# First projection stage reordered: both index blocks first, heads turned beside the memory keys, page gather after the decode heads' loads

## What was changed

Block 1 is now the second indexer block and block 2 the memory keys. The gate tables' loads and the gate arithmetic are placed in the indexer block. The turnings stand between the matmuls of the memory keys' two tiles, and the last one (the decode rows) at the start of the memory values' first tile. The decode heads (`qi4`, `ktn`) and `pick` are loaded by SyncE within the first stage, into other buffers (`k.sck`, `k.rbias`), and no longer in `select`; the semaphores that `select` waited on for them are gone. Page gather 0 waits for those loads (`heads_in`) as well as for the memory keys' last matmul; gather 1 at the start of `select` waits for nothing. TensorE's wait at the first tile behind block 0, for the copies of the first memory tile's turned rows, is dropped there.

```diff
--- before.py
+++ after.py
@@ -281,10 +281,10 @@
 
 
     MEM_K, MEM_V = -1, -2
-    BLOCKS = [[(C_IQ, 288), (C_I, 8)], [(MEM_K, HW)], [(C_IQ + 288, 296)], [(MEM_V, HW)]]
+    BLOCKS = [[(C_IQ, 288), (C_I, 8)], [(C_IQ + 288, 296)], [(MEM_K, HW)], [(MEM_V, HW)]]
     N_B = len(BLOCKS)
-    GATES, INDEX, LAST = 1, 2, 3
-    PIECES = {0: (4, (0, 14016)), 1: (2, (2368, 6464)), 2: (2, (11648, 14016)), 3: (2, (0, 4096))}
+    INDEX, KEYS, LAST = 1, 2, 3
+    PIECES = {0: (4, (0, 14016)), 1: (2, (2368, 4736)), 2: (2, (8192, 12288)), 3: (2, (0, 4096))}
 
     def __init__(self):
         self.TILES = [(b, t) for b, segs in enumerate(self.BLOCKS) for t in range(N_TILES if segs[0][0] >= 0 else N_MEM // P)]
@@ -356,7 +356,9 @@
     g_turned, g_kept, r_stored, kidx_stored = (
         S("group_turned"), S("group_kept"), S("rot_stored"), k.queue_sems("kidx_stored", 2))
     ix_ord = S("ix_rotary_order")
-    iws_out = S("iws_stored")
+    iws_out, heads_in = S("iws_stored"), S("decode_heads_loaded")
+    k.qi4 = k.sck.rearrange("p u (j n) -> p u j n", n=NS)
+    k.ktn, k.pick = k.rbias[:, 0:NS], k.rbias[:, NS:NS + 16].rearrange("p (s c) -> p s c", s=2)
     (k.pti_in,), (k.wcol_in,), k.pages = k.queue_sems("pti_loaded", 1), k.queue_sems("wcol_loaded", 1), k.queue_sems("pages_loaded", 2)
     ROWS = QT + 3
     with ExitStack() as st:
@@ -429,8 +431,8 @@
 
         def turned_at(m):
 
-            i, v = fp.FIRST[fp.INDEX], fp.FIRST[fp.LAST]
-            return {i + 5: {4: 0, 14: 1}, i + 6: {8: 2, 15: 3}, i + 7: {8: 4}, i + 8: {0: 5}, v: {2: 6, 7: 7, 12: 8}}.get(m, {})
+            i, mk = fp.FIRST[fp.INDEX], fp.FIRST[fp.KEYS]
+            return {mk: {1: 0, 4: 1, 8: 2, 12: 3}, mk + 1: {0: 4, 4: 5, 8: 6, 12: 7}, mk + 2: {0: 8}}.get(m, {})
 
         @block.sync
         def _(sp):
@@ -510,35 +512,54 @@
                     store(n - 3)
             store(QT)
             sp.dma_start(k.pti[:], ins["page_table"].rearrange("(p b) j -> (b j) p", b=2)).then_inc(k.pti_in, 16)
-            sp.wait_ge(done, fp.FIRST[1])
+            stores_landed(fp.FIRST[fp.INDEX])
             sp.wait_ge(normed, ROWS)
-            load_w(2, 0)
-            load_w(2, 1)
-            stores_landed(fp.FIRST[fp.GATES])
             sp.wait_ge(turned, ROWS)
             gates.load(sp)
-            for m in range(fp.FIRST[1], fp.FIRST[2]):
+            sp.wait_ge(done, fp.FIRST[fp.INDEX])
+            load_w(fp.KEYS, 0)
+            load_w(fp.KEYS, 1)
+            first, keys = fp.FIRST[fp.INDEX], fp.FIRST[fp.KEYS]
+            for m in range(first, keys):
                 store(m)
+                if m == first + 3:
+                    load_r(0)
+                    load_r(1)
+                if m == first + 6:
+                    gates.store(sp)
+                if m == first + 7:
+                    load_r(2)
+                    load_r(3)
+            sp.wait_ge(done, keys)
             load_w(fp.LAST, 0)
             load_w(fp.LAST, 1)
-            for m in range(fp.FIRST[2], fp.FIRST[3]):
-                store(m)
-                if m == fp.FIRST[2] + 4:
-                    gates.store(sp)
-                if m > fp.FIRST[2]:
-                    load_r(m - fp.FIRST[2] - 1)
+            sp.dma_start(k.pick[:, :, :], ins["pick"].rearrange("p (s c) -> p s c", s=2)).then_inc(heads_in, 16)
+            load_r(4)
+            load_r(5)
+            store(keys)
+            load_r(6)
+            load_r(7)
             load_r(QT)
             for s in range(DEC_B):
                 sp.dma_start(k.iws[s, :, :].rearrange("h t -> t h"),
                              k.proj[SEQ + DEC_T * s:SEQ + DEC_T * (s + 1), C_IW:C_MQ]).then_inc(iws_out, 16)
-            for m in range(fp.FIRST[3], fp.ALL):
-                store(m)
+            store(keys + 1)
             sp.wait_ge(iws_out, 16 * DEC_B)
             for b2 in range(2):
                 for s2 in range(2):
                     r = 64 * b2 + 32 * s2
                     sp.dma_start(k.wcol[r:r + 32, :], k.iws.rearrange("(p b) h t -> b (h t) p", b=2)[b2]
                                  ).then_inc(k.wcol_in, 16)
+            sp.wait_ge(r_stored, 32 * N_TILES)
+            for s2 in range(2):
+                half = slice(64 * s2, 64 * s2 + 64)
+                for par in range(2):
+                    sp.dma_start(k.qi4[half, par, :, :], k.headT[64 * par:64 * par + 64, T_IQ:T_IK, SEQ:TOK]
+                                 ).then_inc(heads_in, 16)
+            sp.dma_start(k.ktn[0:64, :], k.headT[0:IDX_D, T_IK, SEQ:TOK]).then_inc(heads_in, 16)
+            for m in range(keys + 2, fp.ALL):
+                store(m)
+            sp.wait_ge(heads_in, 16 * 6)
             for j in range(P_BANKS):
                 m = fp.ALL + j
                 sp.wait_ge(stored[m % P_BANKS], fp.stored_by(m))
@@ -560,11 +581,11 @@
                 pool.wait_ge(ix_done, n + 1)
                 nc.gpsimd.dma_start(outs[f"{who}_kidx"][dst, :], rixs[n % 2][0:r, IDX_H, :]
                                     ).then_inc(kidx_stored[n % 2], 16)
-                if n == 7:
-                    pool.wait_ge(done, fp.FIRST[fp.LAST])
-                    nc.gpsimd.indirect_dma_start(
-                        out=flat[:, 8192:16384], out_offset=None, in_=ins["cache_kidx"][:, :],
-                        in_offset=bass.IndirectOffsetOnAxis(ap=k.pti[:, 0:1], axis=0)).then_inc(k.pages[0], 16)
+            pool.wait_ge(done, fp.FIRST[fp.LAST])
+            pool.wait_ge(heads_in, 16 * 6)
+            nc.gpsimd.indirect_dma_start(
+                out=flat[:, 8192:16384], out_offset=None, in_=ins["cache_kidx"][:, :],
+                in_offset=bass.IndirectOffsetOnAxis(ap=k.pti[:, 0:1], axis=0)).then_inc(k.pages[0], 16)
             for u in range(2):
                 pool.wait_ge(kidx_stored[u], 16 * ((N_TILES + 1 - u) // 2))
 
@@ -663,11 +684,10 @@
                 if t < N_TILES:
                     evacuate(t)
             for m in range(N_TILES, fp.ALL):
-                if m == fp.FIRST[fp.GATES] + 2:
+                if m == fp.FIRST[fp.INDEX] + 3:
                     gates.scalar(act, 0)
-                if m == fp.FIRST[fp.GATES] + 3:
                     gates.scalar(act, 1)
-                if m == fp.FIRST[fp.GATES] + 5:
+                if m == fp.FIRST[fp.INDEX] + 5:
                     gates.scalar(act, 2)
                 for n in turned_at(m).values():
                     keep_group(n, 0)
@@ -708,7 +728,7 @@
                     pe.wait_ge(w_loaded[b], 32)
                 if prior is not None:
                     pe.wait_ge(copied, prior + 1)
-                if m == N_TILES + 1:
+                if m == N_TILES + 2:
                     pe.wait_ge(kept_a, 2 * ROWS)
                     pe.wait_ge(kept_v, 2 * ROWS)
                 for c in range(KT):
@@ -738,8 +758,6 @@
                 multiply(t, {KT // 2: lambda: turning(t + 1)})
             for m in range(N_TILES, fp.ALL):
                 if m == N_TILES:
-                    pe.wait_ge(kept_a, 2 * ROWS - 2)
-                    pe.wait_ge(kept_v, 2 * ROWS - 2)
                     multiply(m, {KT // 2: lambda: turning(ROWS - 1)})
                     continue
                 multiply(m, {c: lambda n=n: turn_groups(n) for c, n in turned_at(m).items()})
@@ -798,7 +816,7 @@
     nc, ins, outs = k.nc, k.ins, k.outs
     S = k.sem
     fq = Quads()
-    const, small, pick_in = S("select_consts"), S("select_small"), S("pick_loaded")
+    small = S("select_small")
     pages = k.pages
     pages_turned, kt_a, kt_v = S("pages_turned"), S("keysT_by_act"), S("keysT_by_dve")
     unit_turned, dotted, relu_s, summed = S("unit_turned"), S("unit_dotted"), S("unit_relu"), S("unit_summed")
@@ -874,11 +892,9 @@
         causal = spare[:, :].rearrange("p (t n) -> p t n", t=2)
         vals = k.sb("vals", [P, TOPK], at=st)
         cidx = k.sb("cidx", [P, TOPK], U32, at=st)
-        qi4 = vals[:, :].rearrange("p (u j n) -> p u j n", u=2, n=NS)
-        ktn = k.sb("ktn", [P, NS], at=st)
+        qi4, ktn, pick = k.qi4, k.ktn, k.pick
         rn = k.sb("rn", [P, 16], at=st)
         iw = k.sb("iw", [P, 6, IDX_H], at=st)
-        pick = k.sb("pick_sb", [P, 2, 8], at=st)
         nbias = k.sb("nbias", [P, DEC_T], at=st)
         kpos = k.sb("kpos_sb", [P, 512], at=st)
         qrel = k.sb("qrel_sb", [P, 2 * QT], at=st)
@@ -974,13 +990,6 @@
 
         @block.sync
         def _(sp):
-            sp.dma_start(pick[:, :, :], ins["pick"].rearrange("p (s c) -> p s c", s=2)).then_inc(pick_in, 16)
-            for s2 in range(2):
-                half = slice(64 * s2, 64 * s2 + 64)
-                for par in range(2):
-                    sp.dma_start(qi4[half, par, :, :], k.headT[64 * par:64 * par + 64, T_IQ:T_IK, SEQ:TOK]
-                                 ).then_inc(const, 16)
-            sp.dma_start(ktn[0:64, :], k.headT[0:IDX_D, T_IK, SEQ:TOK]).then_inc(const, 16)
             for s2 in range(2):
```

(3 more changed lines are left out.)

## The program it belongs to

```python
u = rmsnorm(x, g_pre);  P = u @ w_in               # one projection; its columns belong to several branches
qi = rope(P[idx_q].reshape(.., 8, 64), pos)        # indexer queries, 8 heads of 64
ki = rope(P[idx_k], pos)                           # indexer key, one head of 64
wi = P[idx_w]                                      # a weight for each of the 8 heads
ig, fg = P[ml_i], P[ml_f]                          # mLSTM gates, 4 heads each
mk, mv = rmsnorm(mem, g_mem) @ w_mem_k, rmsnorm(mem, g_mem) @ w_mem_v     # 256 memory tokens, outputs of the layer
# stage behind it, decode: scores of the 8192 past keys, read by page from a pool
ki_past = cache_kidx[page_table]                   # (8, 64 pages x 128 slots, 64)
score = sum_h(wi[h] * relu(qi[h] . ki_all));  top 256 keys of each query are attended to
```

## The kernel as it stood

| | before |
|---|---|
| time, median of 3 runs (lowest to highest) | 2779.2 us (2775.99 to 2781.82) |
| profiled execution, its time / its span | 2777.77 us / 2776.0 us |
| granted TensorE clock, mean over the span | 0.99 |
| PE busy | 2710.4 us (98%) |
| DVE / ACT / POOL busy | 1247.2 / 581.6 / 407.2 us |
| PE busy in 0 to 100, 100 to 200, 200 to 300 us | 86.66 / 96.44 / 87.97 us |
| DMA, mean over the span | 123 GB/s |

### Profiler output for the unedited kernel

One profiled execution on the slowest core, in us unless ns is written; L12 is line 12 of the kernel. 1 busy time (PEld: TensorE's weight loads), 2 busy tenths in 40 slices (PEclk: granted clock), 3 DMA queues, 4 the chain that ended last, 5 costly groups with the idle time before them and its releaser, 6 DMA issues.

```text
span 2776.0 us, 36002 instructions
## 1 busy us (share of the span) xinstructions
PE 2710.4 (98%) x13915; PEld 1927.5 (69%) x13915; DVE 1247.2 (45%) x2149; ACT 581.6 (21%) x1369; POOL 407.2 (15%) x826
## 2 busy tenths in 40 slices
PE   8998999999999999999999999999999999899998
PEld 6674468856844488888888888888755555455553
DVE  3242588867755753142232234442232233345553
ACT  3122458760000000000011100100232222122211
POOL 0000013320000000000000023330113300333331
PEclk9999999999999999999999999999999999999999
DMA  6557312212222312322332254562564411975652
GB/s 224 112 154 248 117 36 69 72 45 72 85 78 73 104 45 62 85 65 83 107 117 81 82 150 139 163 193 93 192 231 144 147 51 51 298 229 171 204 172 83
DMA packets 272710, 341.99 MB, mean 123 GB/s; under 512 B 40893, under 2 KB 225461, under 8 KB 267261
## 3 DMA queue, kind: packets, MB, share of 16 engines
q1 hardware_dynamic: 238940, 262.19, 30.3%
q0 software_dynamic: 16528, 67.92, 7.9%
q10 hardware_dynamic: 17072, 9.58, 1.1%
HBM read 262.16 MB, written 80.01 MB: 123 GB/s over the span
## 4 chain that ended last, share of the span: by engine, by line
PE 86%; DMA 2%; DVE 1%; issue 1%; SPq 0%; ACT 0%; POOL 0%; DVEq 0%; ACTq 0%; POOLq 0%
PE sbank L1491 44%; PE sbank L1488 10%; PE kept_bank L3305 8%; PE kept_bank L2251 7%; PE sbank L1371 2%; PE kept_bank L2279 1%; PE at_bank_dots L2233 1%; PE mo_bank_dots_num L3270 1%; PE sbank L1256 1%; PE mo_bank_kv L3281 1%; PE sbank L1334 1%; PE mo_bank_kv L3328 1%; PE at_bank_turn L2219 1%; PE kept_bank L2298 1%; PE at_bank_dec L2309 1%
## 5 line engine op out<-in xcount | busy, mean ns | idle before, releaser
L1491 PE MATMUL sbank<-w,xT 128*128 128x256 f32 x3200 | 699.8, 379 | 0.0
L1491 PEld LDWEIGHTS sbank<-w,xT 128*128 128x128 f32 x3200 | 605.9, 190 | 85.0 <-issue 3.3
L1491 PE MATMUL sbank<-w,area 128*128 128x256 f32 x1664 | 361.4, 379 | 0.0
L1971 DVE TENSOR_TENSOR pout_b<-pout_b,sbank 128x256 f32<-128x256 f32 x320 | 134.4, 421 | 500.4 <-PE sbank L1491 411.4
L1491 PEld LDWEIGHTS sbank<-w,area 128*128 128x128 f32 x1664 | 315.8, 190 | 42.8
L1934 DVE TENSOR_TENSOR w<-w 128x2048 f32<-128x2048 f32 x63 | 142.9, 2289 | 318.9 <-PE sbank L1491 255.7
L1586 ACT ACTIVATE pout_b<-sbank 128x256 f32<-128x256 f32 x120 | 45.1, 382 | 892.9 <-PE sbank L1491 660.7
L1491 PE MATMUL sbank<-w 128*128 128x256 f32 x832 | 183.6, 382 | 2.6 <-issue 2.6
L1491 PEld LDWEIGHTS sbank<-w 128*128 128x128 f32 x832 | 159.1, 191 | 24.7 <-issue 2.8
L1488 PE MATMUL sbank<-xT,w 128*128 128x512 f32 x384 | 166.6, 593 | 0.0
L1488 PEld LDWEIGHTS sbank<-xT,w 128*128 128x128 f32 x384 | 72.7, 190 | 90.1 <-issue 90.0
(11 more groups left out here) (483 smaller groups left out, 3448.6 us busy)
## 6 DMA issues: line engine op xcount, KB each, us to landing
w<-in_w_in SPq DMA_DIRECT2D x64, 1024.0 KB, 5.3
proj<-pout_b SPq DMA_DIRECT2D x208, 128.0 KB, 1.8
area<-in_x_prompt SPq DMA_DIRECT2D x16, 1024.0 KB, 7.4
attention_then_units<-proj SPq DMA_DIRECT2D x128, 128.0 KB, 3.9
area<-roped_q_of_decode POOLq DMA_DIRECT2D x32, 256.0 KB, 4.1
w<-in_w_out SPq DMA_DIRECT2D x4, 2048.0 KB, 14.9
y_of_groups_b_c<-out_parts SPq DMA_DIRECT2D x32, 256.0 KB, 2.3
mo_dec_states<-in_state_mlstm_C SPq DMA_DIRECT2D x32, 256.0 KB, 6.2
```

The lines of the kernel that those rows point to most:

```text
L1491: last = nc.tensor.matmul(bank[t][:, 0:256], x(c, t * P, (t + 1) * P), at[name][:, c, :], start=first_ and c == 0, stop=c == 7, skip_group ...
L1971: nc.vector.tensor_tensor(out[:, t, :], x[:, t, :], product_at(n, t), ALU.add).then_inc(sums_read, 1)
```

## Measured

Run time stayed within half a per cent, up by 0.27%.

| | before | changed kernel |
|---|---|---|
| time, median of 9 runs each (lowest to highest) | 2779.11 us (2774.11 to 2783.06) | 2785.95 us (2783.61 to 2793.06) |
| ratio to before, 95% interval | | 1.0027 (1.0015 to 1.0040): slower by 0.27% |
| profiled execution, its time / its span | 2777.77 / 2776.0 us | 2785.92 / 2784.1 us |
| last matmul of the first stage ends | 217.43 + 17.43 = 234.86 us | 219.66 + 29.27 = 248.93 us |
| TensorE's first work in the next stage | 241.75 us | 252.78 us |

A forecast was written before the change was run, and what follows sets the result against it. The prediction took TensorE, 98% busy, as the bound: 2.6 + 2.5 + 3.6 = 8.7 us removed, perhaps 1 more, against 2 us of new waits, net 7 us, giving 2772.0 us, range 2766 to 2779.

The forecast's parts named there:

- What bounds it, TensorE: Whole kernel: TensorE, 98% busy, stays the bound, so all of the net 7 us reaches the end.
- What the change removes: First stage, boundary and next stage: TensorE waits of 2.6 + 2.5 + 3.6 = 8.7 us go, perhaps 1 more.
- The wait of 2.6 us at the first memory tile: First stage: this 2.6 us wait goes, as an indexer tile that needs no memory rows takes the position.
- The wait at the boundary of the two stages: TensorE idles 6.9 us there; with all heads stored before gather 0, the last store leaves about 2.5 us earlier.
- Not waiting for the decode heads in the next stage: Next stage: saves TensorE 2.1 us and about 1.5 us behind it, 3.6 us; gather 1 goes out at its start.
- What the change adds: Nine turnings, 2.6 to 3.5 us of matmuls apart, beside the 4 MB load: 2 us of new waits.
- the undisturbed cycle of copy and store: First stage's turnings: ScalarE's cycle of 3.6 us, 188.88 to 192.51, just keeps pace with their spacing.
- one copy that had waited 6.43 us: Kernel before: one store beside other traffic held ScalarE's next copy for 6.43 us.
- The way to a slower kernel: Turnings: cycle stretched to 5 or 6 us, TensorE loses about 14 us, gather 0 lands late: 2785 us; slower 0.07.

## Review

### Why the prediction was wrong

The prediction was 2772.0 us (2766 to 2779), faster by 7 us; the kernel took 2785.95 us against 2779.11, slower by 6.8 us.

- **What bounds it, TensorE: right.** TensorE is 97 to 98% busy, and what the first stage lost or won went through to the end: the stage's end came 14.1 us later, 6.3 us were won back in the 20 us behind it, and the span grew by 8.1 us.
- **What the change removes, put at 8.7 us: right in each term.** These are three waits of TensorE. The wait of 2.6 us at the first memory tile is gone. The wait at the boundary of the two stages was forecast to shrink by 2.5 us and went from 6.9 to 3.9. Not waiting for the decode heads in the next stage was to give 3.6 us, and gave 3.3. Together 8.9 us.
- **What the change adds, put at 2 us of new waits: this step failed.** A turning is TensorE's transposes of one tile's heads; ScalarE copies them to the one buffer `heads_turned` and stores them, and the next copy waits for that store. In the changed kernel TensorE waited 13.2 us before three of the nine turnings, and lost some 6.0 us more since the matmuls behind each wait ran at the lower clock level (granted clock 0.50 from 219 to 222 us, 1.00 before the waits): 19.3 us, or 16.2 more than the 3.05 us that it waited before the turnings in the kernel before, in place of 2. Less the 8.9 us removed that is +7.3 us, against 6.8 in the medians and 8.1 in the spans of the profiled executions. The step took the undisturbed cycle of copy and store, 3.6 us, as the rule, and one copy that had waited 6.43 us as the exception. In the changed kernel a head store beside other traffic held the next copy for 8.5, 8.7 and 10.3 us; and the kernel before already had copies that waited 6.43, 8.91 and 18.59 us for one.
- **The price of an idle stretch was counted as its length.** Nearly half as much again (6.0 on 13.2 us) came on top by the clock; the forecast had no term for it, though the kernel before shows 0.76 as granted clock in its 6.9 us of idling at the boundary and 0.66 in the 5.3 us right behind it.
- **The way to a slower kernel was named, and given 7 in 100.** It said that stores and reloads behind the 4 MB load of the memory values' weights would stretch the cycle, for 2785 us. The time came out so; the mechanism only in part. The load causes one of the three waits; and page gather 0, issued at 231.2 us and landed 13.4 us later, before the stage's last matmul ended, did not hold TensorE up.

**The main cause** of the 6.8 us: TensorE's waits before three turnings and the lower clock behind them cost 16.2 us more than the same work cost before, where the change saves 8.9. The nine turnings now stand 2.6 to 3.5 us of matmuls apart, and each needs the head store of the tile before it to have landed; three of those stores stood beside transfers that delay a landing to 8 to 10 us. Which ones is shown by taking them away. With the eight copies of the index weights (32 elements of 4 bytes each) moved, the wait of 6.3 us before the last turning was gone, and 2781.5 us measured. With the gates' eight small stores moved too, the first wait of 3.35 us was gone (and the store before it landed in 3.0 us in place of 6.8). With the 4 MB load left out (and the memory values not computed) and the rest as in the changed kernel, the wait of 3.58 us was gone, and 2780.4 us measured. With all three away 0.65 us of waits was left of 13.2 and the stage's last matmul ended 20 us earlier, so the close spacing alone costs nearly nothing. What it is in the small transfers that delays a landing in another queue these runs do not show. The single buffer is not the cause by itself: with two, the kernel still took 2782.5 us, since the reloads for the rotation lie behind the same load, and TensorE waited 9.0 us for one of them.

The kernel before issued the same small transfers, and its stores suffered too. One of its copies waited 8.91 us, and the turning behind it 0.23 us (ScalarE's row, then TensorE's, in the kernel before):

```profile
216.33 0.75 ACT L646 ACTIVATE heads_turned<-rbank 128x512 f32<-128x512 f32 x2 [8.91 <-DMA headT<-heads_turned]
```
```profile
217.07 0.43 PE L701 MATMUL rbank<-ident_sb,area 32*128 32x32 f32 x5 [0.23 <-ACT heads_turned L646]
```

Its turnings were spread over 43 us from 174 to 217. From the copy that this store belongs to (206.66) to the end of the matmuls ahead of that turning (216.84) TensorE had 10.2 us of other things; in the changed kernel the same distance is 5.5 us (207.27 to 212.75), and it waited 6.32 us. The change took away that room, and put the load into the turnings.

Moving the small transfers behind the turnings is no remedy by itself: with the index weights' copies and the gates' stores put beside the page gather and ahead of the last store in SyncE's order, they made the boundary 16.1 us instead of 3.9, and the kernel took 2786.1 us.

### What to carry to other kernels

Where a chain of copy, store and reuse of one buffer runs beside other transfers, cost its cycle by the slowest landing that the profile shows near such traffic, not by the undisturbed one; and look for small transfers, which move next to nothing and can still hold back landings in other queues. When transposes or other side work is moved closer together, count the slack that each piece loses, and add to each wait of TensorE the slower matmuls behind it. A transfer moved out of one critical stretch goes into the next one of the same queue: look at what is issued behind it.

### What the runs showed of the hardware

- **Small transfers cost landings, not bandwidth.** Eight copies of 0.1 KB each, issued from 205.0 to 209.9 us, were followed by a stretch from 214 to 219 us without a single packet, in which a 256 KB store from another queue had not yet landed (9.8 us; 1.7 to 4.2 us for all of them where the small copies and the load were away). Beside a 4 MB gather and with the gates' stores behind them the same eight copies took until 248.2 us, 27 us after the last was issued.
- **Not every small store does it.** In the kernel before, a 256 KB head store issued at 175.5 us, among the gates' five stores of 16.5 KB, landed in 2.4 us; the next, issued at 181.0, 2 us behind the last of the eight, took 6.2 us. Which of them delays a landing, and by what, is open.
- **The clock falls behind waits of a few us, and the length of the wait alone does not tell how much.** After 3.35 us of idling the granted clock was 0.69 in the next 5.5 us, and after 6.32 us it was 0.50 in the next 3; the 13.2 us of waits brought some 6.0 us of slower matmuls. In other kernels of this case eight records that take 3.60 us took 5.15 behind a wait of 2.99 us and 3.60 behind one of 2.56, yet 64 records that take 27.73 us took 29.43 behind a wait of 1.93 us (granted clock 0.70 in the first 3.6 us of them).
